# Moving two of three turnings from TensorE to VectorE, and the product with V a panel later, in a one-layer hybrid encoder step

## The chip, the core and the metric

The kernel runs on one core of one Trainium2 chip. The metric is the device time of one execution in microseconds (us). TensorE runs the matmuls, VectorE, ScalarE and GpSimd the elementwise work, and SyncE issues the loads of the weights.

## What is computed

One step of a one-layer encoder over 256 prompt frames and 64 sample frames, taken together as 320 tokens (`TOK`), in fp32, model width 2048:

```python
n = rmsnorm(h); u = n @ w_in       # q_A k_A v_A q_B k_B v_B, forget logits, gate_A, gate_B
# mixer A: 8 heads x 128, every 64-frame chunk sees itself and 8 chunks back, learned bias
# mixer B: 8 heads x 128, causal, logits += F[t] - F[s], F = cumsum(log sigmoid(...))
p = softmax(q @ k.T * SCALE + bias_or_decay); o = p @ v
m = sigmoid(ga) * (o_A @ w_a_proj) + sigmoid(gb) * (o_B @ w_b_proj)
h = h + m @ w_o
h = h + square(relu(rmsnorm(h) @ w_up)) @ w_down
h = h + (ple @ w_ple_proj) * sigmoid(rmsnorm(h) @ w_ple_gate)
y = rmsnorm(h)
```

The sample's 64 queries also see 128 cached keys and values, the prompt's do not. Outputs are y, the keys and values of both mixers, the log-forget values and the rolled band buffer.

## The kernel before

**Panels.** Every large product is cut into panels of 128 output columns over 2048 rows of a weight. A panel arrives as two slabs of 128 x 1024 (`w_raw`, four slots). ScalarE copies a slab to `w_hi` (L628) in a rounded format (fp32r), VectorE makes `w_lo = w_raw - w_hi` (L947), and `multiply` runs 16 steps of three matmuls, 48 in all: hi*hi, hi*lo, lo*hi (L394 to L396), each over 320 tokens. Two banks of PSUM alternate between panels, four slots between slabs. TensorE waits at each half of a panel for `slab_lo_ready` (`s_wlo`). VectorE's program places the evacuation of panel t ahead of the subtraction for panel t+2, so that wait also protects the bank.

**Units.** A unit is one head of one mixer: 16 units, head 0 mixer A, head 0 mixer B, head 1 mixer A, and so on. The three panels q, k, v of a unit are multiplied first (`unit`, three panels). While the three panels of the next unit run, the attention of the unit before is threaded between them, in a fixed order that is written out in each engine's own program:

- behind the first panel, `scores`: three fp32 matmuls into the banks SCORES and SAMPLE (L415 to L417), and three TensorE transposes of V into the bank VALUES (L419).
- VectorE adds the bias and takes the maxima (`logits`, L985, L986, L991), ScalarE copies V's rows out of the bank (L686) and takes the exponentials (`exps`, L692), VectorE inverts the sums (L997), GpSimd multiplies by them (`normalise`, L1313) in three pieces, two of the prompt and then the sample's.
- in the middle of the third panel, `turn`: five TensorE transposes of the probabilities (L429 to L433: two for the sample, three for the prompt), then ScalarE copies the bank out to `probs_t` (L699).
- behind the third panel, `attend`: five fp32 matmuls of V's rows with the turned probabilities (L443 to L447) into the rest of the bank SAMPLE. ScalarE and VectorE then split the result into `o_hi` and `o_lo` (L704, L1003).

ScalarE also issues, ahead of the exponentials, the transfers of `load_unit` (bias or decay rows, cached keys and values for the unit that comes) and `store_kv`. GpSimd makes the mask or decay in `make_bias` (L1296 to L1306). The last unit is threaded into the first gate panels (`T_MERGE`): `scores` in the middle of the first, `turn` in the middle of the second, `attend` behind it.

Waits are semaphores; `after(engine, sem, value)` waits unless the value is zero. `stand` waits on the engine's sequencer.

Of the kernel before, what the change touches and what calls it, by code (L numbers as in the profile page):

```python
# [24 lines left out]
P = 128  # L25
# [95 lines left out]
def hybrid_layer(nc, io):  # L121
    from contextlib import ExitStack

    with ExitStack() as ctx:
# [3 lines left out]
        def sem(name):  # L128
            return ctx.enter_context(nc.semaphore(name))
# [58 lines left out]
        o_acc = banks[:, SAMPLE, S1:S1 + TOK]  # L188
# [82 lines left out]
        s_vcopy = sem("value_rows_ready")  # L271
        s_turn = sem("probs_turned")
        s_tcopy = sem("turned_probs_ready")
# [93 lines left out]
        def _(pe):  # L367
# [36 lines left out]
            def scores(u):  # L404
# [12 lines left out]
                nc.tensor.matmul(banks[:, SAMPLE, S0:S1], q[:, 0:P], k[:, 0:S1], start=True, stop=True)  # L417
                for j in range(3):
                    tr = nc.tensor.transpose(banks[:, VALUES, j * HD:(j + 1) * HD], v[:, j * P:(j + 1) * P], ident[:, :])  # L419
                tr.then_inc(s_score, 1)  # L420

            def turn(u):

                pe.wait_ge(s_prob, u.count(3, 3))

                after(pe, s_tcopy, u.count())
                b = banks[:, TURNED, :]
# [3 lines left out]
                nc.tensor.transpose(b[:, P:2 * P], probs[:, P0:P1], ident[:, :])  # L431
                nc.tensor.transpose(b[:, 2 * P:3 * P], probs[:, P1:P1 + P], ident[:, :])
                nc.tensor.transpose(b[:, 3 * P:4 * P], probs[:, P1 + P:P2], ident[:, :]).then_inc(s_turn, 1)  # L433
# [70 lines left out]
            unit(Panel(T_UNIT + 3), Unit(0, 0))  # L504
            with pe.Fori(1, HEADS) as i:
                t = Panel(T_UNIT, 6, i)
                unit(t, Unit(i - 1, 1))
                unit(t.plus(3), Unit(i, 0))
            last = Unit(HEADS - 1, 1)
            mix_in(Panel(T_MERGE), between=lambda: scores(last))  # L510
# [110 lines left out]
        def _(act):  # L621
# [60 lines left out]
            def exps(u):  # L682

                act.wait_ge(s_score, u.count(1, 1))
                after(act, s_pv, u.count())
                nc.scalar.activation(v_rows[:, :], banks[:, VALUES, 0:3 * HD], ACT.Copy).then_inc(s_vcopy, 1)  # L686

# [7 lines left out]
            def copy_turned(u):  # L695

                act.wait_ge(s_turn, u.count(1, 1))
                after(act, s_pv, u.count())
                nc.scalar.activation(probs_t[:, :], banks[:, TURNED, :], ACT.Copy).then_inc(s_tcopy, 1)  # L699
# [82 lines left out]
            split_output(Unit(0, 0))  # L782

            def unit(t, before, this):

                split_weights(t.plus(2))
                load_unit(this)
                store_kv(before)
# [5 lines left out]
                split_output(before)  # L794

            with act.Fori(1, HEADS) as i:
                t = Panel(T_UNIT, 6, i)
                unit(t, Unit(i - 1, 1), Unit(i, 0))
                unit(t.plus(3), Unit(i, 0), Unit(i, 1))
# [21 lines left out]
            split_weights(t.plus(2), (0,))  # L821
            store_kv(last)
# [118 lines left out]
        def _(dve):  # L941
# [37 lines left out]
            def logits(u):  # L979
# [4 lines left out]
                after(dve, s_turn, u.count())  # L984
                nc.vector.tensor_tensor(probs[:, P0:P2], banks[:, SCORES, 0:P2 - P0], bias[m][:, P0:P2], ALU.add).then_inc(s_logit, 1)  # L985
# [13 lines left out]
            def split_output(u):  # L999
# [3 lines left out]
                nc.vector.tensor_tensor(blk(o_lo, n), o_acc, f32(blk(o_hi, n)), ALU.subtract).then_inc(s_olo, 1)  # L1003

# [62 lines left out]
            nc.vector.memset(probs[NEW:P, S0:S1], 0.0).then_inc(s_zero, 1)  # L1067
# [40 lines left out]
            split_weights(Panel(7), (0,))  # L1108
            split_output(Unit(0, 0))
            split_weights(Panel(7), (1,))  # L1110

            def unit(t, before, this):
                evacuate(t, this, 0)
                split_weights(t.plus(2), (0,))
                logits(before)
# [6 lines left out]
                split_output(before)  # L1122
                split_weights(t.plus(4), (1,))

            with dve.Fori(1, HEADS) as i:
                t = Panel(T_UNIT, 6, i)
                unit(t, Unit(i - 1, 1), Unit(i, 0))
                unit(t.plus(3), Unit(i, 0), Unit(i, 1))
# [315 lines left out]
```

## Time and profile before

| | |
|---|---|
| median of 3 runs | 1894.53 us (1893.93 to 1895.15) |
| the profiled execution's own time | 1894.25 us |
| its span in the trace | 1892.4 us |
| granted TensorE clock, mean | 0.999 |
| TensorE matmul busy | 1882.9 us (99%) |
| VectorE busy | 894.3 us (47%) |
| ScalarE busy | 726.8 us (38%) |
| GpSimd busy | 193.9 us (10%) |
| DMA, mean | 154 GB/s |

The span runs from the first to the last instruction of the trace; the execution's own time is 1.85 us longer. The matmuls are pipelined: the length of one in the trace is longer than the step from its start to that of the next, so what TensorE can do is read from starts, not from lengths. The part with the units ends at about 412 us of the span; the rest is panels alone.

### The profile page before, as it was taken

The numbers are of one execution on the slowest core, as the hardware profiler recorded it, in microseconds if no ns is written. First come the engines' busy times: TensorE is split into PE (matmuls) and PEld (weight loads), VectorE is DVE, ScalarE is ACT, GpSimd is POOL, SyncE is SP. The second block draws the span as 40 slices with busy tenths as digits, with TensorE's granted clock in tenths as the row PEclk, the third lists the DMA queues.
The fourth block names the chain that finished last, engine by engine and source line by source line (L and its number), as shares of the span: only waits on it lengthen the run. The fifth ranks groups of instructions, "written<-read, shape, count | busy, mean of one in ns | idle before, by whom it ended". The sixth has DMA issues, their size and how long they took to land.

```text
span 1892.4 us, 34998 instructions
## 1 busy us (share of the span) xinstructions
PE 1882.9 (99%) x12883; PEld 1879.1 (99%) x12883; DVE 894.3 (47%) x1122; ACT 726.8 (38%) x907; POOL 193.9 (10%) x280
## 2 busy tenths in 40 slices
PE   9999999999999999999999999999999999999998
PEld 9999999999999999999999999999999999999998
DVE  8544444444444444555443444444444344455544
ACT  6334443343333333334333333333333233333554
POOL 0111111120000000220100011000100001122121
PEclk9999999999999999999999999999999999999999
DMA  7544444546444444444444444444444444444442
GB/s 263 169 158 163 161 161 163 164 138 214 148 155 133 157 154 139 149 155 152 144 156 155 140 149 155 156 145 143 152 146 154 146 149 142 153 153 145 152 149 100
DMA packets 94306, 292.36 MB, mean 154 GB/s; under 512 B 13072, under 2 KB 26536, under 8 KB 94120
## 3 DMA queue, kind: packets, MB, share of 16 engines
q1 hardware_dynamic: 75760, 275.32, 44.3%
q10 hardware_dynamic: 18520, 16.69, 2.9%
q8 instruction: 17, 0.28, 0.1%
q14 instruction: 9, 0.07, 0.0%
HBM read 284.08 MB, written 9.46 MB: 155 GB/s over the span
## 4 chain that ended last, share of the span: by engine, by line
PE 99%; DVE 0%; DMA 0%; ACT 0%; issue 0%; SPq 0%; ACTq 0%
PE banks L394 31%; PE banks L396 31%; PE banks L395 31%; PE banks L470 0%; PE banks L471 0%; PE banks L472 0%; PE banks L416 0%; PE banks L419 0%; PE banks L417 0%; PE banks L568 0%; PE banks L566 0%; PE banks L567 0%; DMA h<-in_x_t 0%; PE banks L445 0%; PE banks L444 0%; PE banks L447 0%
## 5 line engine op out<-in xcount | busy, mean ns | idle before, releaser
L628 ACT ACTIVATE w_hi<-w_raw 128x1024 fp32r<-128x1024 f32 x510 | 539.7, 1061 | 996.4 <-PE banks L396 987.7
L394 PE MATMUL banks<-x_hi,w_hi 128*128 128x320 f32 x2512 | 780.6, 311 | 0.0
L396 PE MATMUL banks<-x_hi,w_lo 128*128 128x320 f32 x2512 | 776.2, 309 | 0.0
L395 PE MATMUL banks<-x_lo,w_hi 128*128 128x320 f32 x2512 | 776.1, 309 | 0.0
L947 DVE TENSOR_TENSOR w_lo<-w_raw,w_hi 128x1024 fp32r<-128x1024 f32 x510 | 605.0, 1222 | 23.7 <-ACT w_hi L628 23.6
L395 PEld LDWEIGHTS banks<-x_lo,w_hi 128*128 128x128 f32 x2512 | 471.8, 188 | 0.2
L394 PEld LDWEIGHTS banks<-x_hi,w_hi 128*128 128x128 f32 x2512 | 471.7, 188 | 0.2
L396 PEld LDWEIGHTS banks<-x_hi,w_lo 128*128 128x128 f32 x2512 | 471.6, 188 | 0.0
L394 PE MATMUL banks<-o_hi,w_hi 128*128 128x320 f32 x1280 | 395.6, 309 | 0.0
L396 PE MATMUL banks<-o_hi,w_lo 128*128 128x320 f32 x1280 | 395.5, 309 | 0.0
L395 PE MATMUL banks<-o_lo,w_hi 128*128 128x320 f32 x1280 | 395.5, 309 | 0.0
L394 PEld LDWEIGHTS banks<-o_hi,w_hi 128*128 128x128 f32 x1280 | 240.3, 188 | 0.0
L395 PEld LDWEIGHTS banks<-o_lo,w_hi 128*128 128x128 f32 x1280 | 240.3, 188 | 0.0
L396 PEld LDWEIGHTS banks<-o_hi,w_lo 128*128 128x128 f32 x1280 | 240.3, 188 | 0.0
L1174 DVE TENSOR_TENSOR h<-banks,h 128x320 f32 x80 | 39.4, 492 | 263.2 <-PE banks L396 263.2
L1348 POOL TENSOR_TENSOR tmp<-tmp 128x320 f32<-128x320 f32 x64 | 46.2, 722 | 741.5 <-DVE tmp L1188 741.5
L1188 DVE SCALAR_TENSOR_TENSOR tmp<-banks,rstd 128x320 f32<-128x320 f32 x64 | 31.5, 492 | 137.6 <-PE banks L396 137.6
L1337 POOL TENSOR_TENSOR sq<-h 128x320 f32 x47 | 33.9, 722 | 584.5 <-DVE h L1174 504.0
L1131 DVE TENSOR_TENSOR tmp<-banks,rstd 128x320 f32<-128x320 f32 x47 | 23.1, 491 | 126.6 <-PE banks L396 126.6
L1192 DVE TENSOR_TENSOR o_lo<-tmp,o_hi 128x320 f32 (+1 forms) x64 | 31.5, 492 | 104.7 <-ACT o_hi L860 103.4
L394 PE MATMUL banks<-m_hi,w_hi 128*128 128x320 f32 x256 | 79.1, 309 | 0.0
L395 PE MATMUL banks<-m_lo,w_hi 128*128 128x320 f32 x256 | 79.1, 309 | 0.0
(159 smaller groups left out, 1046.0 us busy)
## 6 DMA issues: line engine op xcount, KB each, us to landing
w_raw<-in_w_slabs SPq DMA_DIRECT2D x515, 512.0 KB, 4.1
out_kv_t<-k_t ACTq DMA_DIRECT2D x16, 160.0 KB, 3.7
out_kv_t<-v_t ACTq DMA_DIRECT2D x16, 160.0 KB, 4.4
h<-in_x_t ACTq DMA_DIRECT2D x1, 2560.0 KB, 10.2
out_y<-y_rows SPq DMA_DIRECT2D x4, 512.0 KB, 4.0
h<-in_x_t SPq DMA_DIRECT2D x3, 640.0 KB, 9.2
f_keys<-f_rows ACTq DMA_DIRECT2D x8, 224.0 KB, 3.1
bias_rows<-in_rel_rows ACTq DMA_DIRECT2D x1, 1024.0 KB
```

Source lines behind the costliest of these rows:

```text
L394: nc.tensor.matmul(out, w_hi[:, slot, ws], hi[:, xs], start=k == lo_k, stop=False)
L395: nc.tensor.matmul(out, w_hi[:, slot, ws], lo[:, xs], start=False, stop=False)
L396: mm = nc.tensor.matmul(out, w_lo[:, slot, ws], hi[:, xs], start=False, stop=k == hi_k)
L628: nc.scalar.activation(w_hi[:, slot, :], w_raw[:, slot, :], ACT.Copy).then_inc(s_whi, 1)
L947: nc.vector.tensor_tensor(w_lo[:, slot, :], w_raw[:, slot, :], f32(w_hi[:, slot, :]), ALU.subtract).then_inc(s_wlo, 1)
L1131: nc.vector.tensor_tensor(tm(dst), summed(t, base), rstd[:, :], ALU.mult).then_inc(s_acc, 1)
L1174: nc.vector.tensor_tensor(blk(h, n), summed(t), blk(h, n), ALU.add).then_inc(s_acc, 1)
L1188: nc.vector.scalar_tensor_tensor(out=tm(0), in0=acc, scalar=0.0, in1=rstd[:, :], op0=ALU.max, op1=ALU.mult).then_inc(s_acc, 1)
L1192: nc.vector.tensor_tensor(blk(o_lo, n), tm(1), f32(blk(o_hi, n)), ALU.subtract).then_inc(s_olo, 1)
L1337: nc.gpsimd.tensor_tensor(sq[:, :], blk(h, n), blk(h, n), ALU.mult).then_inc(s_sq, 1)
L1348: nc.gpsimd.tensor_tensor(tm(1), tm(0), tm(0), ALU.mult).then_inc(s_sqr, 1)
```

## The change

Five things change for each of the 16 units.

1. V's three TensorE transposes and ScalarE's copy of them (L419, L686) go. VectorE writes V's rows itself with `turn_values`: 16 block transposes, each of one group of 32 partitions by three blocks of 32 columns, into the 32 partitions where the rows belong.
2. The sample's two TensorE transposes go. `turn_sample` makes 8 block transposes on VectorE, each 32 partitions by two blocks of 32 columns.
3. TensorE keeps the prompt's three transposes. It waits for two of the three normalised pieces, no longer for all three. ScalarE's copy shrinks from 128x512 to 128x384.
4. `attend` of a unit moves: it stood behind the third panel, and stands now behind the first panel of the following unit, ahead of that unit's `scores`. `split_output` moves with it, on ScalarE behind `load_unit`, on VectorE ahead of `logits`. The product goes into the bank VALUES, which is free now.
5. Loops over heads start at 2, not 1; two units more are written out.

```diff
-        o_acc = banks[:, SAMPLE, S1:S1 + TOK]
+        o_acc = banks[:, VALUES, 0:TOK]
...
-                after(pe, s_olo, u.count())
-                after(pe, s_vcopy, u.count())
...
-                for j in range(3):
-                    tr = nc.tensor.transpose(banks[:, VALUES, j * HD:(j + 1) * HD], v[:, j * P:(j + 1) * P], ident[:, :])
-                tr.then_inc(s_score, 1)
...
-                pe.wait_ge(s_prob, u.count(3, 3))
+                pe.wait_ge(s_prob, u.count(3, 2))
...
-                nc.tensor.transpose(b[:, 0:P], probs[:, 0:P], ident[:, :])
-                nc.tensor.transpose(b[:, NEW:NEW + P], probs[:, NEW:NEW + P], ident[:, :])
...
                 pe.wait_ge(s_tcopy, u.count(1, 1))
-                pe.wait_ge(s_vcopy, u.count(1, 1))
-
-                pe.wait_ge(s_logit, u.count(2, 2))
+                pe.wait_ge(s_sturned, u.count(1, 1))
+                pe.wait_ge(s_vrows, u.count(1, 1))
+
+                after(pe, s_olo, u.count())
...
-            def unit(t, before):
+            def unit(t, earlier, before):
 
                 mix_in(t)
-                if before:
-                    scores(before)
+                if earlier:
+                    attend(earlier)
+                scores(before)
                 mix_in(t.plus(1))
-                mix_in(t.plus(2), between=(lambda: turn(before)) if before else None)
-                if before:
-                    attend(before)
+                mix_in(t.plus(2), between=lambda: turn(before))
...
+            def last_scores():
+                attend(Unit(HEADS - 1, 0))
+                scores(last)
+
+            mix_in(Panel(T_MERGE), between=last_scores)
...
+            def turn_values(u):
+
+                after(dve, s_pv, u.count())
+                dve.wait_ge(s_acc, u.count(3, T_UNIT + 3))
+                for i in range(4):
+                    for j in range(4):
+                        src = by_block(v_t[u.mixer][32 * i:32 * i + 32], 0, 3, P, 32 * j)
+                        tr = nc.vector.transpose(by_block(v_rows[32 * j:32 * j + 32], 0, 3, P, 32 * i), src)
+                tr.then_inc(s_vrows, 1)
+
+            def turn_sample(u):
+
+                dve.wait_ge(s_prob, u.count(3, 3))
+                after(dve, s_pv, u.count())
+                for i in range(NEW // 32):
+                    for j in range(4):
+                        src = by_block(probs[32 * i:32 * i + 32, 32 * j:32 * j + P], 0, 2, NEW, 0)
+                        tr = nc.vector.transpose(by_block(probs_t[32 * j:32 * j + 32], 0, 2, NEW, 32 * i), src)
+                tr.then_inc(s_sturned, 1)
...
+            def unit(t, earlier, before, this):
                 evacuate(t, this, 0)
                 split_weights(t.plus(2), (0,))
+                split_output(earlier)
                 logits(before)
                 split_weights(t.plus(2), (1,))
                 invert(before)
+                turn_values(before)
                 evacuate(t.plus(1), this, 1)
-                split_weights(t.plus(3))
+                split_weights(t.plus(3), (0,))
+                turn_sample(before)
+                split_weights(t.plus(3), (1,))
                 evacuate(t.plus(2), this, 2)
-                split_weights(t.plus(4), (0,))
-                split_output(before)
-                split_weights(t.plus(4), (1,))
+                split_weights(t.plus(4))
...
             last = Unit(HEADS - 1, 1)
             t = Panel(T_MERGE)
-            split_weights(t.plus(2), (0,))
+            split_output(Unit(HEADS - 1, 0))
             logits(last)
+            turn_values(last)
             invert(last)
             gate_logits(t, 0)
-            split_weights(t.plus(2), (1,))
+            split_weights(t.plus(2))
+            turn_sample(last)
```

On TensorE, between the first and the second panel of a unit in the loop, this stands before (`k_t,q_t` are the scores, `ident,v_t` the turning of V; rows of registers are left out as "..."):

```order
L396 MATMUL banks<-x_hi,w_lo 128x320
...
L415 MATMUL banks<-k_t,q_t 128x128
L416 MATMUL banks<-k_t,q_t 128x256
L417 MATMUL banks<-k_t,q_t 128x192
L419 MATMUL banks<-ident,v_t 128x128 x3
...
L394 MATMUL banks<-x_hi,w_hi 128x320
```

And this stands there in the changed kernel, whose lines have other numbers (`probs_t` with `v_cache` and `v_rows` is the product with V):

```order
L437 MATMUL banks<-probs_t,v_cache 128x64
L438 MATMUL banks<-probs_t,v_rows 128x64
L439 MATMUL banks<-probs_t,v_rows 128x128
L440 MATMUL banks<-probs_t,v_rows 128x128
L441 MATMUL banks<-probs_t,v_rows 128x128
...
L414 MATMUL banks<-k_t,q_t 128x128
L415 MATMUL banks<-k_t,q_t 128x256
L416 MATMUL banks<-k_t,q_t 128x192
```

The five products of the earlier unit now stand directly ahead of the three scores, and the three transposes behind them are gone.

On VectorE, this is one turn of the unit's program in the loop before, from the first panel's evacuation on:

```order
L972 SCALAR_TENSOR_TENSOR q_t<-banks,rstd 128x320
...
L947 TENSOR_TENSOR w_lo<-w_raw,w_hi 128x1024
...
L985 TENSOR_TENSOR probs<-banks,bias 128x384
L986 TENSOR_TENSOR probs<-banks,bias 64x192
...
L947 TENSOR_TENSOR w_lo<-w_raw,w_hi 128x1024
...
L997 RECIPROCAL inv_sum<-exp_sum 128x3
L977 TENSOR_TENSOR k_t<-banks,rstd 128x320
...
L947 TENSOR_TENSOR w_lo<-w_raw,w_hi 128x1024
...
L947 TENSOR_TENSOR w_lo<-w_raw,w_hi 128x1024
L977 TENSOR_TENSOR v_t<-banks,rstd 128x320
...
L1003 TENSOR_TENSOR o_lo<-banks,o_hi 128x320
```

And in the changed kernel:

```order
L945 TENSOR_TENSOR w_lo<-w_raw,w_hi 128x1024
...
L1002 TENSOR_TENSOR o_lo<-banks,o_hi 128x320
...
L984 TENSOR_TENSOR probs<-banks,bias 128x384
L985 TENSOR_TENSOR probs<-banks,bias 64x192
...
L945 TENSOR_TENSOR w_lo<-w_raw,w_hi 128x1024
...
L996 RECIPROCAL inv_sum<-exp_sum 128x3
L1015 STREAM_TRANSPOSE v_rows<-v_t 32x3x32 x16
...
L975 TENSOR_TENSOR k_t<-banks,rstd 128x320
...
L945 TENSOR_TENSOR w_lo<-w_raw,w_hi 128x1024
L1025 STREAM_TRANSPOSE probs_t<-probs 32x2x32 x8
...
L945 TENSOR_TENSOR w_lo<-w_raw,w_hi 128x1024
L975 TENSOR_TENSOR v_t<-banks,rstd 128x320
```

The 16 transposes stand between the reciprocal and the second panel's evacuation, the 8 between the two subtractions for the next panel, and `o_lo` has moved from the end of the turn to a place ahead of the logits.

## Rows read from the trace of the kernel before

**Rows 1.** The page: span, and the chain that ended last by engine.

```profile
span 1892.4 us, 34998 instructions
PE 99%; DVE 0%; DMA 0%; ACT 0%; issue 0%; SPq 0%; ACTq 0%
```

**Rows 2.** TensorE's waits, longest first: releaser, us, times, longest.

```profile
PE banks L484 <- DVE m_lo L1010: 1.5, 1, 1.5
```

**Rows 3.** The chain in order of time, `scores` of two units: start, us.

```profile
65.88 0.43 PE banks L416 x2
...
378.96 0.43 PE banks L416 x2
```

**Rows 4.** TensorE's timeline inside one panel: start, us, line, operands.

```profile
179.31 0.31 PE L394 MATMUL banks<-x_hi,w_hi 128*128 128x320 f32 x1
...
182.83 0.31 PE L394 MATMUL banks<-x_hi,w_hi 128*128 128x320 f32 x1
```

**Rows 5.** TensorE's timeline around `scores`, with V's three transposes (L419).

```profile
161.68 0.31 PE L396 MATMUL banks<-x_hi,w_lo 128*128 128x320 f32 x1
...
162.81 0.49 PE L419 MATMUL banks<-ident,v_t 128*128 128x128 f32 x3
...
163.29 0.30 PE L395 MATMUL banks<-x_lo,w_hi 128*128 128x320 f32 x1
```

**Rows 6.** TensorE's timeline around `turn`, five transposes from L429 on.

```profile
173.55 0.31 PE L396 MATMUL banks<-x_hi,w_lo 128*128 128x320 f32 x1
173.69 0.27 PE L429 MATMUL banks<-ident,probs 128*128 128x128 f32 x1
173.80 0.27 PE L430 MATMUL banks<-ident,probs 128*128 128x128 f32 x1
...
174.39 0.31 PE L395 MATMUL banks<-x_lo,w_hi 128*128 128x320 f32 x1
```

**Rows 7.** TensorE's timeline around `attend`, last matmul ahead and second behind.

```profile
177.61 0.31 PE L396 MATMUL banks<-x_hi,w_lo 128*128 128x320 f32 x1
...
179.02 0.30 PE L395 MATMUL banks<-x_lo,w_hi 128*128 128x320 f32 x1
```

**Rows 8.** VectorE's timeline of the same unit, idle before in brackets.

```profile
163.66 0.55 DVE L985 TENSOR_TENSOR probs<-banks,bias 128x384 f32<-128x384 f32 x1
164.13 0.34 DVE L986 TENSOR_TENSOR probs<-banks,bias 64x192 f32<-64x192 f32 x1
164.40 0.86 DVE L991 TENSOR_REDUCE neg_max<-probs 128x1 f32<-128x128 f32 x3
...
167.99 0.18 DVE L997 RECIPROCAL inv_sum<-exp_sum 128x3 f32<-128x3 f32 x1 [1.61 <-ACT probs L692]
```

**Rows 9.** ScalarE's timeline of the same unit; ACTq are transfers it issues.

```profile
162.37 0.36 ACTq L658 DMA_DIRECT2D bias<-bias_rows  x1
...
164.32 0.39 ACTq L672 DMA_DIRECT2D v_cache<-in_v_cache  x1
...
165.51 0.36 ACTq L680 DMA_DIRECT2D out_kv_t<-v_t  x1
...
166.45 0.40 ACT L692 ACTIVATE probs<-probs,neg_max 128x128 f32<-128x128 f32 x1
```

**Rows 10.** GpSimd's timeline: the first decay tile, one `normalise`, a later decay tile.

```profile
62.23 1.25 POOL L1301 TENSOR_SCALAR bias<-f_keys,f_query 64x192 f32<-64x192 f32 x3 [11.64 <-DMA v_cache<-in_v_cache]
...
168.39 2.25 POOL L1313 TENSOR_SCALAR probs<-probs,inv_sum 128x128 f32<-128x128 f32 x3 [17.20 <-DVE inv_sum L997]
...
194.92 3.25 POOL L1301 TENSOR_SCALAR bias<-f_keys,f_query 64x192 f32<-64x192 f32 x3
```

**Rows 11.** VectorE's groups up to 440 us, shapes apart: busy us, mean ns.

```profile
L947 DVE TENSOR_TENSOR w_lo<-w_raw,w_hi 128x1024 fp32r<-128x1024 f32 x104 | 127.2, 1238 | 2.9 <-ACT w_hi L628 2.9
...
L991 DVE TENSOR_REDUCE neg_max<-probs 128x1 f32<-128x128 f32 x16 | 4.3, 269 | 0.0
```

**Rows 12.** TensorE's timeline, `scores` of the last unit, in the middle of the first gate panel.

```profile
399.14 0.38 PE L415 MATMUL banks<-k_t,q_t 128*128 128x128 f32 x2
```

More of the change, by code:

```diff
@@ L503, in _ @@
                         token_sums(0, 1)
-            unit(Panel(T_UNIT + 3), Unit(0, 0))
-            with pe.Fori(1, HEADS) as i:
+            unit(Panel(T_UNIT + 3), None, Unit(0, 0))
+            unit(Panel(T_UNIT + 6), Unit(0, 0), Unit(0, 1))
+            unit(Panel(T_UNIT + 9), Unit(0, 1), Unit(1, 0))
+            with pe.Fori(2, HEADS) as i:
                 t = Panel(T_UNIT, 6, i)
-                unit(t, Unit(i - 1, 1))
-                unit(t.plus(3), Unit(i, 0))
+                unit(t, Unit(i - 1, 0), Unit(i - 1, 1))
+                unit(t.plus(3), Unit(i - 1, 1), Unit(i, 0))
             last = Unit(HEADS - 1, 1)
-            mix_in(Panel(T_MERGE), between=lambda: scores(last))
+            def last_scores():
+                attend(Unit(HEADS - 1, 0))
+                scores(last)
+            mix_in(Panel(T_MERGE), between=last_scores)
             mix_in(Panel(T_MERGE + 1), between=lambda: turn(last))
@@ L781, in _ @@
             split_weights(Panel(7), (1,))
-            split_output(Unit(0, 0))
-            def unit(t, before, this):
+            def unit(t, earlier, before, this):
                 split_weights(t.plus(2))
                 load_unit(this)
+                split_output(earlier)
                 store_kv(before)
@@ L793, in unit @@
                 split_weights(t.plus(4), (1,))
-                split_output(before)
-            with act.Fori(1, HEADS) as i:
+            unit(Panel(T_UNIT + 6), Unit(0, 0), Unit(0, 1), Unit(1, 0))
+            unit(Panel(T_UNIT + 9), Unit(0, 1), Unit(1, 0), Unit(1, 1))
+            with act.Fori(2, HEADS) as i:
                 t = Panel(T_UNIT, 6, i)
-                unit(t, Unit(i - 1, 1), Unit(i, 0))
-                unit(t.plus(3), Unit(i, 0), Unit(i, 1))
+                unit(t, Unit(i - 1, 0), Unit(i - 1, 1), Unit(i, 0))
+                unit(t.plus(3), Unit(i - 1, 1), Unit(i, 0), Unit(i, 1))
             def sigmoid(t, src, dst):
@@ L984, in logits @@
                 after(dve, s_turn, u.count())
+                after(dve, s_sturned, u.count())
                 nc.vector.tensor_tensor(probs[:, P0:P2], banks[:, SCORES, 0:P2 - P0], bias[m][:, P0:P2], ALU.add).then_inc(s_logit, 1)
@@ L1003, in split_output, with by_block @@
                 nc.vector.tensor_tensor(blk(o_lo, n), o_acc, f32(blk(o_hi, n)), ALU.subtract).then_inc(s_olo, 1)
+            def by_block(t, first, count, stride, at):
+                return t[:, first:first + count * stride].rearrange("p (n c) -> p n c", n=count)[:, :, at:at + 32]
+            def turn_values(u):
[14 more added lines that the diff above has]
+                tr.then_inc(s_sturned, 1)
             def split_slab(s):
@@ L1107, in _, with unit @@
             evacuate(Panel(T_UNIT + 5), Unit(0, 1), 2)
[L1108 to L1112, printed above, removed]
+            dve.wait_ge(s_zero, 4)
+            turn_values(Unit(0, 0))
+            turn_sample(Unit(0, 0))
+            split_weights(Panel(7))
+            def unit(t, earlier, before, this):
                 evacuate(t, this, 0)
                 split_weights(t.plus(2), (0,))
+                split_output(earlier)
                 logits(before)
@@ L1117, in unit @@
                 invert(before)
+                turn_values(before)
                 evacuate(t.plus(1), this, 1)
-                split_weights(t.plus(3))
+                split_weights(t.plus(3), (0,))
+                turn_sample(before)
+                split_weights(t.plus(3), (1,))
                 evacuate(t.plus(2), this, 2)
-                split_weights(t.plus(4), (0,))
-                split_output(before)
-                split_weights(t.plus(4), (1,))
-            with dve.Fori(1, HEADS) as i:
+                split_weights(t.plus(4))
+            unit(Panel(T_UNIT + 6), Unit(0, 0), Unit(0, 1), Unit(1, 0))
+            unit(Panel(T_UNIT + 9), Unit(0, 1), Unit(1, 0), Unit(1, 1))
+            with dve.Fori(2, HEADS) as i:
                 t = Panel(T_UNIT, 6, i)
-                unit(t, Unit(i - 1, 1), Unit(i, 0))
-                unit(t.plus(3), Unit(i, 0), Unit(i, 1))
+                unit(t, Unit(i - 1, 0), Unit(i - 1, 1), Unit(i, 0))
+                unit(t.plus(3), Unit(i - 1, 1), Unit(i, 0), Unit(i, 1))
             def gate_logits(t, dst, base=0):
```

24 lines of the change are left out of this document (11 added, 13 removed).

## The prediction

> **What bounds the kernel now.** I read the page first: the chain that ended last is TensorE in 99% of the span [rows 1]. Then the list of TensorE's waits: the longest is 1.5 us, once, at the start, and none is named behind the first panels [rows 2]. So in the part with the units no other engine is waited for, and a microsecond off TensorE's program is a microsecond off the time, as long as that stays so. Third, the timeline, by starts: from 179.31 to 182.83 stand 24 matmuls, 0.1467 us each, so a panel of 48 takes 7.04 us [rows 4]. The chain shows `scores` of the units in a fixed beat: from 65.88 to 378.96 are 13 units, 24.08 us each [rows 3]. Three panels are 21.12, so the attention costs TensorE 2.96 us a unit. The timelines say where they lie; I take the start of the second matmul behind a group, less that of the last ahead of it, less two ordinary steps (0.29):
>
> - `scores` with V's transposes: 163.29 - 161.68 - 0.29 = 1.32 us. The transposes begin at 162.81, and the next matmul but one starts at 163.29; with one ordinary step taken off that leaves 0.33 for three, 0.11 each [rows 5].
> - `turn`: 174.39 - 173.55 - 0.29 = 0.55 for five, again 0.11 each, as from 173.69 to 173.80 [rows 6].
> - `attend`: 179.02 - 177.61 - 0.29 = 1.12 [rows 7].
>
> They add up to 2.99, against 2.96 by the beat.
>
> **The change on TensorE.** Five of the eight transposes of a unit go: 5 x 0.11 = 0.55 us. `attend` and `scores` keep their eight matmuls and only stand together. The groups' sum leaves nothing over for going into or out of a group, so I take that as zero; the 0.03 by which the sums differ bounds it, half a microsecond over 16 units either way. 16 x 0.55 = 8.8 us less, if nothing new is waited for. Counted the other way, with TensorE's length of a transpose, 0.27 us [rows 6], five would be 1.35 us and the total 21.6; but the starts are 0.11 apart, and only those bound the engine. The Trainium skill, in "TensorE: Matmul & The Clock Gate", section on PE-mode transpose, puts one at about 275 ns in a kernel's context. The trace has the same length and not the same cost.
>
> **The change on VectorE.** No row shows a block transpose. V's cover 96 elements a partition, the sample's 64. From below: two instructions that follow each other without a wait start 0.27 us apart for 192 elements [rows 8]; at the 1.04 ns an element that the two neighbours' lengths give (0.55 against 0.34 for 192 elements more), 96 would be 0.17 and 64 0.14. From above: a reduction over 128 elements takes 269 ns in full [rows 11], hence 96 take 0.24 and 64 take 0.20. I take the upper ones, since each transpose writes other partitions than its neighbour and no row shows two such instructions overlapped: 16 x 0.24 = 3.8 us and 8 x 0.20 = 1.6 us, 5.4 a unit (3.8 at the lower). The Trainium skill, in "VectorE: DVE Perf Modes", section "Two Vector instructions with no wait between them", says that an instruction which starts in another group of 32 partitions than the last output waits until the earlier ones are finished; by that rule the upper price is the right one. Nothing here shows it yet.
>
> VectorE has room on average. The question is order. I lay the new program along the unit at 162.0, counted from E, the end of a unit's first panel. TensorE: `attend` until E+1.1, `scores` until E+2.1, second panel until E+9.1, `turn` due at E+12.6, third panel ends E+16.5, when the next unit's first panel needs its first `w_lo`, and its second at E+20.
>
> - ScalarE: the loads went out at 162.37, E+0.4 [rows 9]. They overwrite `v_cache`, which `attend` now reads until E+1.1, so E+1.4. The issue lasts until 164.71, 2.3 us, so E+3.7. Only behind it stands `split_output`: o_hi at E+4.3. Issue of the stores adds 1.2 and hides behind VectorE. In a unit of the other kind the issue is about half a microsecond longer.
> - VectorE: o_lo to E+4.8 (0.49). The logits behind it take 163.66 to 165.26, 1.6 us [rows 8]: E+6.4. The exponentials, from 166.45 to the reciprocal at 167.99, are 1.5 us and can start on the first maximum [rows 8, 9]: E+7.6. Reciprocal at E+7.8; before it was 167.99, E+6. The subtraction for the third panel's second half ends at E+7.6 and is wanted at E+13.
> - `turn_values` to E+11.8, evacuation of k (0.5; TensorE's panel ended at E+9.1, so it is late by 2.6) to E+12.3, subtraction (1.24 [rows 11]) to E+13.5, wanted at E+16.5. **Slack 3.0 us**, 2.5 in the other kind of unit. `turn_sample` to E+15.1, second subtraction E+16.4, wanted E+20. Evacuation of v and two subtractions end by E+20, wanted 5 us later.
> - GpSimd: `normalise` is 2.25 us for three pieces, 1.5 for the two that TensorE waits for [rows 10]: from E+8.2 to E+9.7, `turn` due E+12.6. Slack 2.9 us.
>
> So in the loop nothing waits, at either price. A V transpose would have to cost 0.24 + 2.5/16 = 0.40 us for the first stall. SyncE's slab loads wait for the same subtractions; they go out up to 3 us later, but a slab is used two panels, 14 us, later, and lands in 4. In the first unit both turnings stand behind the evacuation of the sixth panel: 0.5 + 3.8 + 1.6 + 1.24 = 7.1 us, wanted after 7.04 + 2.1. Covered by 2 us.
>
> **The last unit** is tighter. `turn(last)` is due one panel behind `scores(last)`, and `turn_values(last)` stands ahead of `invert(last)`. From S = 399.1 [rows 12]: `attend` to S+1.1, o_hi S+1.9, o_lo S+2.5 (in the place of the subtraction), logits S+4.1, `turn_values` S+7.9, reciprocal S+8.1, two pieces by S+10, seen by TensorE at S+10.1. `turn` is due at S + 2.1 + 7.04 = S+9.1. TensorE waits 0.9 to 1.0 us, once; with the lower price of a transpose it waits nothing. I take 0.9.
>
> **The sum.** 8.8 - 0.9 = 7.9 us less. The profiled execution took 1894.25, which is 0.28 under the median of 1894.53. Forecast: 1894.25 - 7.9 = 1886.35 for such an execution, 1886.6 for the median.
>
> **Rivals.**
>
> 1. *GpSimd locked out (slower).* The same GpSimd operations took 1.25 us with VectorE idle and 3.25 us beside VectorE's subtraction, which reads two tiles of SBUF [rows 10]. If a block transpose keeps GpSimd out too, `normalise` starts only behind `turn_values`: the two pieces are done at 11.8 + 1.5 = E+13.3, and beside the next subtraction at worst E+14.5, against E+12.6. TensorE stalls 0.8 to 2 us in each unit, and 16 units cost 13 to 32, less the 8.8 saved: 1899 to 1918, middle 1908. It decides from the point where the two pieces are later than E+12.5, 2.8 us of lock-out. For it: the two rows. Against: the transposes read one tile, not two, and are short, so GpSimd can get in between. The Trainium skill, in "SBUF — State Buffer", section "Who interferes with whom", says that a VectorE instruction with at most one SBUF input outside the two-port modes does not contend with GpSimd, and one with two does; by the first half this rival falls, and on the second the trace agrees. Chance 6 in 100.
> 2. *VectorE late, partly.* A transpose at 0.45 to 0.55 us makes `turn_values` 3.4 to 5 us longer than in my count; less a slack of 2.75 the first `w_lo` of the next unit is 0.6 to 2.2 us late, 16 times, less the 8.8 saved: 1896 to 1921. Against: both neighbouring rows. Chance 5.
> 3. *The last unit and the head wait for nothing, or for more.* Lower price: 1894.53 - 8.8 = 1885.7. With transposes of 0.3 us the wait is 1.9 and the time 1887.7. Both lie in the range of the forecast.
> 4. *A part of the gain goes in small waits*, by the order of ScalarE's transfers ahead of o_hi: if the issue takes 2 us longer than before, the slack of 2.5 is nearly used and some units wait some tenths. 1888 to 1892. Chance 7.
> 5. *Transposes cost their length*: 1894.53 - 21.6 = 1873. The starts speak against. Chance 1.
> 6. *The change does nothing*, because TensorE loses at other places what it sheds. TensorE has no idle that could hide the transposes. Chance 2.
>
> **From chances to numbers.** The forecast with rival 3 has 79 in 100 and spans 1885.2 to 1888.0. A measurement here tells about 0.2%, 3.8 us, from no change, so all that lies under 1890.7 is faster. Faster: 79 + 1 + most of rival 4, 6, makes 86. Same: rival 6, 1 of rival 4 and 1 of rival 2, makes 4. Slower: rival 1 and the other 4 of rival 2, makes 10. The range has to leave out no more than 2 in 10; I take the forecast's own span, with the noise of a median (0.6) and the bottom of rival 4: 1884.8 to 1888.8.
>
> **What would show it.** TensorE's starts: 2.43 us of attention a unit, beat 23.53. No transposes of V; three in `turn` at 0.11. VectorE: 16 + 8 block transposes at 0.24 and 0.20 by starts, reciprocal near E+7.8, k evacuated near E+12. GpSimd's `normalise` still 2.25 us. TensorE's waits: one of about 0.9 us on GpSimd at the last `turn`, none on `w_lo`. The forecast is wrong if TensorE's list of waits names `w_lo` or the normalised pieces 14 times or more, or if the beat is not 0.55 shorter.

## The result: 4.7 us less, where 7.9 were forecast

| | before | after |
|---|---|---|
| median, each over 10 runs | 1894.77 us (1893.93 to 1895.59) | 1890.1 us (1888.7 to 1891.5) |
| ratio, with its 95% interval | | 0.9976 (0.9967 to 0.9984) |
| the profiled execution, and its span | 1894.25, 1892.4 us | 1889.97, 1888.1 us |
| granted clock of that execution | 0.999 | 0.998 |

The kernel is faster by 4.7 us, 0.24%. The forecast was 1886.6 us, 7.9 us less than before, and its range ended at 1888.8, 1.3 us under what was measured. The new runs lie 2.8 us apart, those of before 1.7. Those of them with a granted clock of 0.999 or 1.000 took 1888.70 to 1889.53 us, those with 0.997 or 0.998 took 1889.97 to 1891.5.

The page of the changed kernel, span and chain by engine, to be laid beside [rows 1]:

```profile
span 1888.1 us, 35125 instructions
PE 99%; DVE 1%; DMA 0%; POOL 0%; ACT 0%; issue 0%; SPq 0%; POOLq 0%; ACTq 0%
```

TensorE still sets the time, but POOL and 1% of DVE are new in the chain. TensorE's waits after the change, with releaser, us in total, times and longest, say where:

```profile
PE banks L424 <- POOL probs L1342: 2.8, 1, 2.8
PE banks L477 <- DVE m_lo L1033: 1.5, 1, 1.5
```

The second is the old one of [rows 2]. The first is new: 2.8 us, once, where `turn` wants GpSimd's normalised pieces. The chain in order of time (start, us) has the beat of `scores`, and then the last unit:

```profile
88.73 0.43 PE banks L415 x2
...
371.18 0.43 PE banks L415 x2
...
398.45 3.32 POOL probs L1342 x2
401.81 0.48 PE banks L424
```

From 88.73 to 371.18 are 12 units, 23.54 us each, against 24.08 [rows 3]. The forecast was 23.53. So the loop gave what it should, 16 x 0.545 = 8.7 us, and something outside these 12 units took half of it back.

**The end of the units.** A block transpose (STREAM_TRANSPOSE) turns blocks of 32 x 32. VectorE's timeline in the last unit, changed kernel:

```profile
393.51 4.51 DVE L1015 STREAM_TRANSPOSE v_rows<-v_t 32x96 f32<-32x96 f32 x16
398.05 0.18 DVE L996 RECIPROCAL inv_sum<-exp_sum 128x3 f32<-128x3 f32 x1
398.15 0.46 DVE L1158 TENSOR_TENSOR tmp<-banks,rstd 128x320 f32<-128x320 f32 x1
398.52 2.44 DVE L945 TENSOR_TENSOR w_lo<-w_raw,w_hi 128x1024 fp32r<-128x1024 f32 x2
402.53 1.98 DVE L1025 STREAM_TRANSPOSE probs_t<-probs 32x64 f32<-32x64 f32 x8 [1.56 <-POOL probs L1342]
```

GpSimd's timeline, one `normalise` of the loop and that of the last unit, idle before in brackets:

```profile
166.01 2.24 POOL L1342 TENSOR_SCALAR probs<-probs,inv_sum 128x128 f32<-128x128 f32 x3 [18.42 <-DVE inv_sum L996]
...
398.45 4.05 POOL L1342 TENSOR_SCALAR probs<-probs,inv_sum 128x128 f32<-128x128 f32 x3 [15.57 <-DVE inv_sum L996]
```

Three pieces took 2.24 us in the loop, where they ran beside the block transposes of 165.72 to 170.2. They took 4.05 in the last unit, where the subtractions of 398.52 stand beside them; the two that TensorE waits for took 3.32, as the chain has it. The forecast had priced them by the loop, at 1.5.

Now TensorE itself. Windows of the changed kernel in the last unit (stretch, us; busy us and count of PE, PEld, DVE, ACT, POOL; granted clock; DMA share; GB/s):

```profile
397.00:398.80 1.80, 1.80 (x14) 1.74 (x12) 1.73 (x7) 1.10 (x2) 0.35 (x1) 1.00 0.00 0
398.80:401.80 3.00, 0.20 (x2) 0.00 (x0) 2.17 (x2) 1.35 (x2) 3.00 (x3) 0.89 0.27 74
401.80:404.40 2.60, 2.59 (x11) 2.59 (x12) 1.78 (x8) 0.49 (x1) 1.00 (x2) 0.50 0.89 301
404.40:407.00 2.60, 2.60 (x19) 2.60 (x19) 0.10 (x1) 0.00 (x0) 0.00 (x0) 0.97 0.08 27
...
1879.30:1882.30 3.00, 3.00 (x16) 3.00 (x15) 1.33 (x3) 1.65 (x3) 0.00 (x0) 0.50 1.05 382
```

TensorE stood from 399.0 to 401.8. The clock fell while it stood (the mean of that stretch is 0.89), and behind it the granted clock is 0.50 for 2.6 us, the level of 1.2 GHz, where 2.4 was granted before. The last line is taken up under what stays open. TensorE's timeline shows the price:

```profile
401.81 0.48 PE L424 MATMUL banks<-ident,probs 128*128 128x128 f32 x1 [2.81 <-POOL probs L1342]
...
403.31 0.47 PE L395 MATMUL banks<-x_hi,w_hi 128*128 128x320 f32 x1
403.58 0.47 PE L396 MATMUL banks<-x_lo,w_hi 128*128 128x320 f32 x1
...
404.76 0.32 PE L395 MATMUL banks<-x_hi,w_hi 128*128 128x320 f32 x1
404.91 0.31 PE L396 MATMUL banks<-x_lo,w_hi 128*128 128x320 f32 x1
...
406.97 0.33 PE L437 MATMUL banks<-probs_t,v_cache 128*128 128x64 f32 x2
```

The same matmuls step 0.27 us at 403.31 and 0.15 at 404.76. A wait of 2.8 us is followed by a stretch at half speed that loses some more. The wait itself loses a little more than its 2.8 us: the list counts it from the end of the last matmul's length. By starts the last matmul ahead stands at 398.69, `turn` could have started 0.15 later, at 398.84, and started at 401.81, 2.97 us late. The experiments had to say how much, and what of the forecast's loss was order and what was price.

### The profile page after: what moved, and what is told of

Same layout as the page of the kernel before. It is cut to its first block, busy times and chain, and to the rows that moved or that the text cites. A ratio compares the mean times of both kernels' runs of the same rounds, so it can differ in the third digit from the quotient of the medians.

```text
span 1888.1 us, 35125 instructions
## 1 busy us (share of the span) xinstructions
PE 1877.4 (99%) x12803; PEld 1873.6 (99%) x12803; DVE 987.0 (52%) x1505; ACT 711.2 (38%) x885; POOL 180.6 (10%) x280
## 4 chain that ended last, share of the span: by engine, by line
PE 99%; DVE 1%; DMA 0%; POOL 0%; ACT 0%; issue 0%; SPq 0%; POOLq 0%; ACTq 0%
PE banks L395 31%; PE banks L397 31%; PE banks L396 31%; PE banks L463 0%; PE banks L464 0%; PE banks L465 0%; PE banks L415 0%; PE banks L416 0%; PE banks L588 0%; PE banks L568 0%; PE banks L567 0%; PE banks L566 0%; PE banks L439 0%; DMA h<-in_x_t 0%; DVE v_rows L1015 0%; PE banks L438 0%
```

## The experiments

All are timed against the kernel before, which took 1894.85, 1894.75 and 1894.69 us in the three groups that shared a chip (first e1, e2, e3 and e5; then e4, e6, e7 and e8; then e9), and 1894.77 beside the changed kernel. So a difference between two groups can be off by 0.2 us. Diffs are against the changed kernel.

**e1: the logits' maxima ahead of V's turning, last unit alone.** Theory A says that the last unit's order on VectorE makes the wait, and that the half clock comes with it.

```diff
-            turn_values(last)
             invert(last)
+            turn_values(last)
```

> In the last unit invert stands ahead of turn_values, as it does in the loop; nothing else differs from the changed kernel. Theory A (the gain of 8.8 us is all there, and the last unit gives part of it back: 2.8 us of waiting for the normalised pieces, then about 1.3 us of matmuls at half the granted clock): the wait at the last turn is gone, since GpSimd starts 4.5 us earlier; turn_sample then ends about 1.2 us too late for attend, so TensorE waits 1.2 us for it. Time 1886.5 to 1887.5. Rival B (the wait only shows where TensorE stands, and the shortfall is the moved product, the clock at the very end, or another cost spread over the units): time as the changed kernel's, 1889 to 1891.

Measured: 1887.18 us (1886.88 to 1887.46), ratio 0.996 (0.9946 to 0.9973). GpSimd starts right behind the exponentials, 3.5 us earlier as counted from `attend` (4.5 had been expected), and the subtractions are not beside it; e1's GpSimd timeline:

```profile
395.33 2.24 POOL L1342 TENSOR_SCALAR probs<-probs,inv_sum 128x128 f32<-128x128 f32 x3 [12.05 <-DVE inv_sum L996]
```

The wait at `turn` is gone, and e1's list of TensorE's waits has a smaller one instead:

```profile
PE banks L437 <- issue: 1.1, 1, 1.1
```

That is `attend`. The row names no releaser, but `turn_sample`, which `attend` needs, ended at 404.21 in that run, and `attend` started at 404.31. The granted clock stayed at 1.00 behind this 1.1 us. So one exchanged pair of calls brings 1890.1 - 1887.18 = 2.9 us of the 4 lost.

**e2: the subtractions moved away from GpSimd, V's turning left where it is.** This tells the length of `turn_values` from the slowing of GpSimd.

```diff
-            split_weights(t.plus(2))
             turn_sample(last)
+            split_weights(t.plus(2))
```

> In the last unit turn_sample stands ahead of the subtraction for the next panel, so VectorE waits idle while GpSimd normalises; invert stays behind turn_values. Theory A, second part (GpSimd's two pieces took 3.3 us, not 1.5, because VectorE subtracted beside it): the three pieces take 2.25 us, as in the loop, and the wait at the last turn falls from 2.8 to about 1.1 us; time 1.7 us under the changed kernel's, up to 3 us where the shorter wait also keeps the clock: 1886.5 to 1888.5. Rival (GpSimd is slow there for its own reasons, or starts late only because of the transposes): pieces still 3.3 us, wait 2.8, time as the changed kernel's.

Measured: 1887.22 us (1886.88 to 1887.49), ratio 0.996 (0.9946 to 0.9973). `normalise` starts as late as in the changed kernel and takes 2.24 us again; GpSimd's timeline and TensorE's waits of e2:

```profile
399.02 2.24 POOL L1342 TENSOR_SCALAR probs<-probs,inv_sum 128x128 f32<-128x128 f32 x3 [15.56 <-DVE inv_sum L996]
```

```profile
PE banks L424 <- POOL probs L1342: 1.0, 1, 1.0
```

1.0 us is nearly the 0.9 of the forecast. The 1.8 us between 2.8 and 1.0 are GpSimd beside VectorE's two-input subtraction: GpSimd started 8.75 us behind the start of `attend` in the changed kernel and 8.74 in e2, and only what VectorE did beside it differs. The clock stayed at 1.00 here too. Against e5, below, which has neither wait, this wait of 1.0 us costs 1.2 us.

**e3: the same wait, filled with matmuls.** The clock's share is told apart from the wait by leaving the end of the wait in place and keeping TensorE busy until then.

```diff
+            def fill_and_turn():
+                for _ in range(FILL):
+                    nc.tensor.matmul(banks[:, 3, 0:TOK], x_hi[:, 0:P], x_hi[:, 0:TOK], start=True, stop=True)
+                turn(last)
...
-            mix_in(Panel(T_MERGE + 1), between=lambda: turn(last))
+            mix_in(Panel(T_MERGE + 1), between=fill_and_turn)
```

> 20 idle matmuls of 320 columns, 2.9 us, into an unused bank stand ahead of the last turn; their result goes nowhere. Theory A, third part (the granted clock falls because TensorE stood still for 2.8 us): TensorE reaches the turn at the same moment, the wait is under 0.3 us, and the 24 matmuls behind it step at 0.147 us, not 0.27: about 1.3 us under the changed kernel's, near 1888.8, and its runs lie closer together. Rival (the clock falls for another reason, or the low stretch hides something else): the step stays 0.27 and the time is the changed kernel's, 1890.

Measured: 1888.83 us (1888.70 to 1889.15), ratio 0.9968 (0.9956 to 0.998). e3's windows over the same places:

```profile
399.10:402.00 2.90, 2.90 (x22) 2.82 (x20) 2.12 (x2) 1.31 (x2) 2.90 (x3) 1.00 0.28 69
402.00:404.60 2.60, 2.60 (x20) 2.54 (x19) 1.72 (x8) 0.49 (x1) 1.06 (x3) 1.00 0.90 263
```

And its TensorE timeline, where `turn` and `attend` have the lines 425 and 438:

```profile
402.07 0.33 PE L425 MATMUL banks<-ident,probs 128*128 128x128 f32 x1
...
405.98 0.33 PE L438 MATMUL banks<-probs_t,v_cache 128*128 128x64 f32 x2
```

`turn` starts at 402.07, no earlier than the 401.81 of the changed kernel, and `attend` starts at 405.98, 3.91 us later, against 5.16 (401.81 to 406.97). The stretch at half clock costs 1.25 us in the profiled execution, and the medians agree: 1890.1 - 1888.83 = 1.27. The runs also come together, to 0.45 us from the lowest to the highest. The lowest of both kernels is 1888.70, and the highest of the changed kernel is 1891.5, so what the half clock takes seems to differ from one execution to the next; only one of them is profiled.

**e5: the whole last unit in another order.** VectorE: `invert`, `turn_values`, `turn_sample`, then the gate's evacuation and the subtractions; ScalarE copies the turned probabilities ahead of the sigmoid.

```diff
+            copy_turned(last)
             sigmoid(t, 0, 1)
-            copy_turned(last)
...
-            turn_values(last)
             invert(last)
+            turn_values(last)
+            turn_sample(last)
...
-            turn_sample(last)
```

> The last unit set right as far as I see it: invert, turn_values, turn_sample, then the gate and the subtractions on VectorE; on ScalarE the copy of the turned probabilities ahead of the sigmoid. Theory A: no wait at the last turn nor at the last attend, no low clock there, so all 8.8 us: 1885.7 to 1886.5. Rival B: 1889 to 1891.

Measured: 1886.03 us (1885.54 to 1886.17), ratio 0.9953 (0.994 to 0.9967). No wait is left at `turn` or `attend`, and the gain is 8.8 us, the full 16 x 0.55.

**e4: the move alone.** All eight transposes back on TensorE, only `attend` stays a panel later.

```diff
-        o_acc = banks[:, VALUES, 0:TOK]
+        o_acc = banks[:, 3, 0:TOK]
...
+                for j in range(3):
+                    tr = nc.tensor.transpose(banks[:, VALUES, j * HD:(j + 1) * HD], v[:, j * P:(j + 1) * P], ident[:, :])
...
+                nc.tensor.transpose(b[:, 0:P], probs[:, 0:P], ident[:, :])
+                nc.tensor.transpose(b[:, NEW:NEW + P], probs[:, NEW:NEW + P], ident[:, :])
```

> Half of the change alone: attend stands behind the first panel of the following unit, ahead of its scores, and all eight transposes of a unit stay on TensorE with ScalarE's copies (the product goes to a bank of its own, for V's transposes keep theirs). Theory A (all of the gain is five transposes a unit at 0.11 us): the beat stays 24.08 us, the time is that of the kernel before, within 1 us: 1894 to 1896. Rival (standing beside the scores saves or costs something of its own, or a wait that the old place hid): off by more than 1.5 us either way.

Measured: 1895.18 us (1894.89 to 1895.76), ratio 1.0002 (0.9993 to 1.0012). The chain of e4, `scores` of two units:

```profile
65.66 0.43 PE banks L415 x2
...
379.46 0.43 PE banks L415 x2
```

13 units take 313.80 us, 24.14 each against 24.08. Where `attend` stands is worth nothing to TensorE; it may cost 0.05 us a unit, which is at the edge of what the timing tells.

**e7: the turning alone.** Transposes on VectorE, `attend` back behind the third panel, the last unit in e5's order.

```diff
-                if earlier:
-                    attend(earlier)
                 scores(before)
                 mix_in(t.plus(1))
                 mix_in(t.plus(2), between=lambda: turn(before))
+                attend(before)
```

> The other half alone: VectorE turns V and the sample's probabilities, and attend stands where it stood before, behind the third panel; the last unit in the good order (invert, turn_values, turn_sample, the copy ahead of the sigmoid). Theory A (the move carries none of the gain, and VectorE's chain ends in time for the old place, near 13.5 us after the first panel's end against 16.5): beat 23.5 us, 1885.7 to 1887. Rival C (the move is needed, since at the old place attend would wait for VectorE's transposes of the sample): a wait of 0.3 to 2 us in each of 16 units, 1890 or more.

Measured: 1895.31 us (1894.75 to 1895.85), ratio 1.0003 (0.9994 to 1.0012). Theory A, which had the loop's gain here too, missed: e5, with the same last unit, took 9.3 us less. The beat is 23.53 as wanted (`scores` from 75.00 to 380.85, 13 units); the loss is in the first unit. e7's list of TensorE's waits, then VectorE's timeline there:

```profile
PE banks L438 <- DVE probs_t L1024: 7.1, 1, 7.1
```

```profile
57.27 0.49 DVE L974 TENSOR_TENSOR v_t<-banks,rstd 128x320 f32<-128x320 f32 x1 [2.30 <-PE banks L397]
57.68 4.50 DVE L1014 STREAM_TRANSPOSE v_rows<-v_t 32x96 f32<-32x96 f32 x16
62.22 1.98 DVE L1024 STREAM_TRANSPOSE probs_t<-probs 32x64 f32<-32x64 f32 x8
```

There both turnings stand behind the evacuation of the sixth panel, and `attend`, at its old place, follows that panel at once: 0.5 + 4.5 + 2.0 = 7 us of wait. TensorE restarts at 64.30, at half the clock, as e7's window shows, and its timeline has the ordinary step again only from 69.4 on:

```profile
64.00:67.00 3.00, 2.70 (x12) 2.73 (x13) 1.42 (x2) 0.09 (x1) 0.33 (x1) 0.50 0.14 22
```

```profile
64.30 0.66 PE L438 MATMUL banks<-probs_t,v_cache 128*128 128x64 f32 x2 [7.06 <-DVE probs_t L1024]
...
69.56 0.31 PE L395 MATMUL banks<-x_hi,w_hi 128*128 128x320 f32 x1
```

From the first of these to the second are 5.26 us, against 2.87 from `attend` at 160.79 to the same matmul behind it in the loop of that run. So behind a wait of 7.1 us the half clock costs 2.4 us.

The forecast had counted this place, 7.1 us of work, as covered by 2 us through the later `attend`.

**e9: e7, but the first unit keeps its eight transposes on TensorE.** This tells whether the move carries anything in the loop, or in the first unit alone. The functions take a flag `pe_turns`, true for Unit(0, 0):

```diff
+                if pe_turns:
+                    for j in range(3):
+                        tr = nc.tensor.transpose(banks[:, VALUES, j * HD:(j + 1) * HD], v[:, j * P:(j + 1) * P], ident[:, :])
+                    tr.then_inc(s_score, 1)
```

> As the run with the transposes moved and attend in its old place, but the first unit keeps all eight transposes on TensorE and ScalarE's copies. Theory F (that run's 7.1 us wait, once, came from the first unit, where attend stood right behind the evacuation of V and both turnings; in the other 15 units the old place is good enough): no such wait, beat 23.5 us, 15 x 0.55 = 8.2 us under the kernel before: 1886 to 1887.3. Rival C (the old place costs waits, or a low clock, in more units than the first): 1889 or more.

Measured: 1886.59 us (1886.17 to 1886.71), ratio 0.9956 (0.9943 to 0.997). No such wait, and a beat of 23.53 in e9's chain, 13 units:

```profile
66.26 0.22 PE banks L415 x2
...
372.19 0.22 PE banks L415 x2
```

15 units at 0.55 are 8.2 us, and 8.1 were gained. The move carries nothing in the loop. Against e7 it is 8.7 us, about the first unit's wait of 7.1 and its half clock of 2.4, less the 0.55 for the five transposes that this unit keeps on TensorE.

**e8: V's turning as 48 transposes of one block**, on top of e5: the price of a block transpose by itself.

```diff
-                        src = by_block(v_t[u.mixer][32 * i:32 * i + 32], 0, 3, P, 32 * j)
-                        tr = nc.vector.transpose(by_block(v_rows[32 * j:32 * j + 32], 0, 3, P, 32 * i), src)
+                        for c in range(3):
+                            src = v_t[u.mixer][32 * i:32 * i + 32, c * P + 32 * j:c * P + 32 * j + 32]
+                            tr = nc.vector.transpose(v_rows[32 * j:32 * j + 32, c * P + 32 * i:c * P + 32 * i + 32], src)
```

> V's 16 transposes of three blocks are written as 48 of one block, three running on the same two groups of 32 partitions, then a change; a look at the starts only. Theory E (an instruction that writes or reads another group of partitions than the last waits for it to finish): two of three starts stand about 0.10 us apart, the third about 0.2. Rival (every block transpose runs out before the next): all starts about 0.2 us apart. The time itself will be worse, since 48 take 6 to 10 us and the loop has some 2 us to spare.

Measured, one run: 1891.35 us, with a wait of 2.0 us for `turn_sample` in the first unit. In the loop the transposes start at 170.23, 170.34, 170.43, 170.60, 170.74, 170.83, 171.00 us, so three that write the same 32 partitions start 0.11 to 0.14 and 0.09 apart, and the next one, which writes others, 0.17 behind the last. In length they are 0.16 to 0.20 us, so the neighbours within a group of three overlap and the one behind the change does not. The change costs less than Theory E had (0.17 against the 0.2 it expected). All 48 take 6.4 us: three blocks in three instructions are 0.40 us, in one 0.28.

**e6: the prompt's probabilities on VectorE as well**, for the 14 units between the first and the last, on top of e5; V's turning goes ahead of `split_output`.

```diff
+            def turn_prompt(u):
+
+                dve.wait_ge(s_prob, u.count(3, 2))
+                after(dve, s_pv, u.count())
+                for i in range(4):
+                    for j in range(4):
+                        src = by_block(probs[32 * i:32 * i + 32, P0:P2], 0, 3, P, 32 * j)
+                        nc.vector.transpose(by_block(probs_t[32 * j:32 * j + 32, P:4 * P], 0, 3, P, 32 * i), src)
```

> More of the same: in 14 of the 16 units VectorE turns the prompt's probabilities too, 16 more transposes of three blocks, 4.5 us; turn_values moves into VectorE's idle stretch ahead of o_lo; the first and the last unit keep TensorE's transposes, and the last unit has the good order. Theory A (each transpose off TensorE is worth 0.11 us as long as VectorE is in time): 14 x 0.33 = 4.6 us under the kernel with the last unit set right, 1881 to 1882, with VectorE busy for nearly all of the 23.2 us of a unit. Rival D (VectorE becomes the bound): w_lo late in each unit, 0.5 us or more, 1886 to 1895.

Measured: 1881.97 us (1881.68 to 1882.06), ratio 0.9931 (0.9918 to 0.9945). e6's chain, `scores` of two units in the middle, and one of its windows:

```profile
135.74 0.43 PE banks L415 x2
158.96 0.43 PE banks L415 x2
```

```profile
158.00:182.00 24.00, 24.00 (x169) 23.95 (x168) 21.76 (x58) 8.71 (x14) 4.41 (x5) 1.00 0.55 175
```

The beat is 23.22, three more transposes of 0.11 less, and VectorE is busy 21.76 of 24 us without TensorE ever waiting for it in the loop. This is the best version of the study, 12.8 us under before and 8.1 under the change as made.

## Why the prediction was wrong: the step of the last unit

**The step that failed is "The last unit".** It put a wait of 0.9 us where the change lost 4.1 by the medians (e5 against the change): 2.97 in the wait, by starts, and 1.25 behind it in the profiled execution. With S = 389.70, the start of the earlier unit's `attend` ahead of `scores(last)` in the changed kernel:

- *`turn_values` is 4.5 us, not 3.8.* A V transpose costs 0.282 us by starts and a sample's 0.247, where the upper bounds of the forecast said 0.24 and 0.20. In groups by shape, changed kernel, up to 440 us (busy us, mean ns of one):

```profile
L1015 DVE STREAM_TRANSPOSE v_rows<-v_t 32x96 f32<-32x96 f32 x256 | 68.6, 268 | 3.2
L1025 DVE STREAM_TRANSPOSE probs_t<-probs 32x64 f32<-32x64 f32 x128 | 30.0, 234 | 3.1 <-POOL probs L1342 1.6
```

  The upper bound was a reduction's length over 128 elements (269 ns), scaled down to 96 and 64. The part that doesn't shrink with the elements makes the difference: 32 elements less bring 35 ns, not 67. Taken unscaled, 269 ns would have been nearly right for V's. The turning began 0.3 earlier than forecast, at S+3.8, so that GpSimd started at S+8.75 against some S+8.5: of the miss this is only 0.25. `turn` was due at S+9.14, as forecast.
- *The two pieces on GpSimd are 3.3 us, not 1.5.* This is the larger miss, 1.8 us, and a row for it was at hand: [rows 10] has three operations of another kind, a decay tile's, at 1.25 us with VectorE idle and at 3.25 beside its subtraction. The forecast used that pair for rival 1, in the loop, and priced the last unit by the loop's 2.25, though `split_weights` stands behind `gate_logits` there. e2 settles it. Rival 1's mechanism was real, in one unit of 16, with another partner than the one feared.
- *The half clock behind the wait is 1.25 us*, and the forecast had no term for it. e3 settles it. A wait of 0.9 would probably have had no such tail, as the 1.0 and 1.1 us of e2 and e1 had none.

With them the sum nearly closes: 8.7 - 2.97 - 1.25 = 4.5 us less than before, against 4.7 between the medians and 4.3 between the two profiled spans. The range ended 1.3 us too low. It took in two prices of a transpose, but neither the second price of GpSimd at this place nor the clock. One reading behind it was short as well, without weight for the sum: TensorE's list of waits in the kernel before also has 0.8 us at L588 and 0.3 at L604, near the end of the program, where the forecast saw none behind the first panels.

**What held.** TensorE was the bound, and a transpose cost it 0.11 us by starts, not the 0.27 of its length: 5 x 0.11 off the beat, and 3 x 0.11 more in e6. Rival 5 is out, and so is rival 6. `attend` and `scores` side by side cost nothing to speak of (e4), nor did the loop wait. VectorE's timeline of the unit that the forecast laid out, changed kernel, where E, the end of the unit's first panel, is 158.0:

```profile
162.59 0.49 DVE L1002 TENSOR_TENSOR o_lo<-banks,o_hi 128x320 f32 x1 [2.83 <-ACT o_hi L700]
...
165.63 0.16 DVE L996 RECIPROCAL inv_sum<-exp_sum 128x3 f32<-128x3 f32 x1
165.72 4.49 DVE L1015 STREAM_TRANSPOSE v_rows<-v_t 32x96 f32<-32x96 f32 x16
170.24 0.49 DVE L975 TENSOR_TENSOR k_t<-banks,rstd 128x320 f32<-128x320 f32 x1
170.65 1.22 DVE L945 TENSOR_TENSOR w_lo<-w_raw,w_hi 128x1024 fp32r<-128x1024 f32 x1
171.78 1.98 DVE L1025 STREAM_TRANSPOSE probs_t<-probs 32x64 f32<-32x64 f32 x8
```

| | forecast | measured |
|---|---|---|
| o_hi seen by VectorE | E+4.3 | E+4.6 |
| reciprocal | E+7.8 | E+7.6 |
| `turn_values` ends | E+11.8 | E+12.2 |
| first `w_lo`, wanted E+16.5 | E+13.5 | E+13.9 |
| `turn_sample` ends | E+15.1 | E+15.8 |

The slack of 3.0 us became 2.6, so rivals 2 and 4 did not come. Rival 1 fell in the loop, since `normalise` took 2.24 us beside the transposes, as it had without them [rows 10]. The Trainium skill, in "SBUF — State Buffer", section "Who interferes with whom", says that a VectorE instruction with at most one SBUF input, outside the two-port modes, does not contend with GpSimd, and that one with two contends with a GpSimd instruction that reads SBUF. This case agrees with both halves: 2.24 us beside the block transposes, which read one tile, and 4.05 beside the subtractions, which read two. The reason given for the upper price of a transpose also held, though that price was still too low. The 16 of V start 0.282 us apart and are 0.268 long, so none overlaps the next, and e8 shows the extra time at each change of output partitions. The Trainium skill, in "VectorE: DVE Perf Modes", section "Two Vector instructions with no wait between them", says that an instruction which writes to another group of 32 partitions than the last one starts only when every earlier one has finished. e8 agrees, with 0.17 us at each change against 0.09 to 0.14 between.

**What the forecast did not ask.** What is the move for? It covers the first unit, where without it TensorE waits 7.1 us and loses 2.4 more behind that (e7; the whole of e7 is 9.3 us behind e5), and nothing else (e9). The forecast had the work of that place, but didn't price it uncovered. No run put V's turning earlier in the first unit's program instead, so whether the move was the only cure there is open.

**Open.** In the profiled execution of the changed kernel the clock is at 0.50 once more, from 1879.3 to 1882.3, and the last 28 transposes take 4.94 us instead of 3.27. The timelines of before and of the changed kernel:

```profile
1882.94 3.27 PE L588 MATMUL banks<-ident,h 128*128 128x128 f32 x28 [0.79 <-ACT y_rows L935]
```

```profile
1878.34 4.94 PE L588 MATMUL banks<-ident,h 128*128 128x128 f32 x28 [0.79 <-ACT y_rows L933]
```

The same wait of 0.8 us stands ahead of them in both, and in all nine experiments as well, whose profiled executions all have 3.27 or 3.28, so neither that wait nor anything that the experiments share with the changed kernel explains it alone. From the start of these 28 to the end of the span it is 9.8 us against 9.5, 0.3 more; that the output's transfers hide the rest is likely, but not shown. No experiment looked for what brings the low clock about. Between e5's gain of 8.8 us and e1's of 7.7 lies the wait of 1.1 at `attend`; e5 changed VectorE's order and ScalarE's at once, and which of the two takes it away was not split.

## What to carry to other kernels

Work taken off the bounding engine pays by the spacing of its starts, and the loop is the easy part to forecast: lay out the first and the last round too, where the order is another and the cover is gone, and price each operation there by the row that has the same neighbour on the other engine. When a wait of TensorE is forecast, ask how near it is to one that brings the clock down, since here a wait of 1.0 us cost 1.2 and one of 2.8 cost 4.1. If a version shows one new wait right behind the loop, exchange two calls before giving up on it: in e1 that brought 2.9 us.

## What the runs showed of the hardware

- The granted clock was at 0.50 behind TensorE's waits of 2.8 us (2.6 us long, 1.25 us lost) and 7.1 us (e7: 2.4 us lost), and stayed at 1.00 behind waits of 1.0 and 1.1 us (e2, e1).
- VectorE's fp32 block transposes: 0.282 us by starts for 32x96, 0.247 for 32x64, and for 32x32 0.09 to 0.14 with the same output partitions and 0.17 where they change (e8).
- GpSimd's normalisation of three 128x128 pieces: 2.24 us beside VectorE's block transposes, 4.05 beside its two-input subtraction.
- Two runs of matmuls side by side, `attend` and `scores`, take TensorE 2.11 us in the changed kernel, as they did apart: 160.09 - 157.69 - 0.29 by starts, reckoned as in the prediction, against 1.12 for `attend` and 0.99 for `scores` without its transposes.
